# Key bias of the global heads inside the low-query product, keys staged by DMA inside SBUF, and a reordered start of the attention slots

**Profile.** One profiled execution on the slowest core, in us unless ns is written; L12 is line 12 of the kernel. 1 busy time (PEld: TensorE's weight loads), 2 busy tenths in 40 slices (PEclk: granted clock), 3 DMA queues, 4 the chain that ended last, 5 costly groups with the idle time before them and its releaser, 6 DMA issues.

```text
span 382.8 us, 4878 instructions; the slowest of 8 cores (380.2 to 382.8 us)
## 1 busy us (share of the span) xinstructions
PE 361.6 (94%) x1738; PEld 293.4 (77%) x1738; DVE 300.5 (78%) x349; ACT 255.6 (67%) x365; POOL 60.8 (16%) x60
## 2 busy tenths in 40 slices
PE   7799999999999879999999999998989999999993
PEld 7588878888888678988777777866777888888872
DVE  4745623845786977877799999999989998899893
ACT  3557623745545987867767897574779767777771
POOL 1557500000050440000233008000220000000001
PEclk9899999999999999999999999999999999999998
DMA  7999710740341486544859999999999999999601
GB/s 188 310 333 329 265 58 0 243 143 0 110 155 65 121 280 214 211 164 166 279 190 286 230 334 343 329 344 330 324 331 332 341 326 316 341 343 338 222 1 55
DMA packets 25544, 88.91 MB, mean 232 GB/s; under 512 B 3240, under 2 KB 3496, under 8 KB 25512
## 3 DMA queue, kind: packets, MB, share of 16 engines
q1 hardware_dynamic: 24368, 84.93, 68.2%
q10 hardware_dynamic: 1152, 3.67, 3.2%
HBM read 88.06 MB, written 0.52 MB: 231 GB/s over the span
## 4 chain that ended last, share of the span: by engine, by line
PE 55%; DVE 26%; ACT 7%; issue 7%; DMA 4%; POOL 0%; SPq 0%; DVEq 0%; POOLq 0%; ACTq 0%
DVE w_lo L987 12%; PE acc L1448 8%; PE acc L1454 8%; PE acc L1451 7%; PE acc L1502 4%; PE acc L1496 4%; PE acc L1499 4%; PE wide L1431 3%; PE wide L1430 3%; PE wide L1436 3%; PE turn_ps L1546 3%; DVE fk L1062 2%; ACT fk L846 2%; DMA x_in<-in_x_blocks 2%; ACT w_hi L768 2%
## 5 line engine op out<-in xcount | busy, mean ns | idle before, releaser
L987 DVE TENSOR_TENSOR w_lo<-raw,w_hi 128x1024 fp32r<-128x1024 f32 x54 | 68.3, 1282 | 12.8 <-ACT w_hi L768 12.4
L987 DVE TENSOR_TENSOR w_lo<-raw_keys,w_hi 128x1024 fp32r<-128x1024 f32 x49 | 63.4, 1318 | 4.2 <-ACT w_hi L768 3.5
L768 ACT ACTIVATE w_hi<-raw 128x1024 fp32r<-128x1024 f32 x56 | 57.6, 1055 | 4.4 <-DMA raw<-in_weights 4.3
L768 ACT ACTIVATE w_hi<-raw_keys 128x1024 fp32r<-128x1024 f32 x50 | 51.5, 1057 | 0.6 <-PE acc L1454 0.6
L987 DVE TENSOR_TENSOR w_lo<-raw_heads,w_hi 128x1024 fp32r<-128x1024 f32 x24 | 28.2, 1218 | 1.3 <-ACT w_hi L768 1.1
L1448 PE MATMUL acc<-w_hi,hT_hi 128*128 128x512 f32 x88 | 28.7, 407 | 0.0
L1454 PE MATMUL acc<-w_lo,hT_hi 128*128 128x512 f32 x88 | 27.7, 396 | 0.0
L1451 PE MATMUL acc<-w_hi,hT_lo 128*128 128x512 f32 x84 | 26.5, 396 | 0.0
L399 PE MATMUL acc<-xg,w_hi 128*128 128x512 f32 x64 | 25.6, 399 | 0.0
L401 PE MATMUL acc<-xg,w_lo 128*128 128x512 f32 x64 | 25.2, 394 | 0.0
L400 PE MATMUL acc<-xg,w_hi 128*128 128x512 f32 x64 | 25.1, 392 | 0.0
(11 more groups left out here) (240 smaller groups left out, 863.9 us busy)
## 6 DMA issues: line engine op xcount, KB each, us to landing
raw<-in_weights SPq DMA_DIRECT2D x56, 512.0 KB, 8.7
raw_keys<-in_weights SPq DMA_DIRECT2D x50, 512.0 KB, 17.4
raw_heads<-in_weights SPq DMA_DIRECT2D x24, 512.0 KB, 17.5
raw_tail<-in_weights SPq DMA_DIRECT2D x10, 512.0 KB, 17.0
raw<-in_x_rows SPq DMA_DIRECT2D x8, 512.0 KB, 13.1
x_in<-in_x_blocks SPq DMA_DIRECT2D x5, 512.0 KB, 14.4
x_in<-in_x_blocks SPq DMA_DIRECT2D x6, 256.0 KB, 9.5
gates<-in_b_branch ACTq DMA_DIRECT2D x3, 512.0 KB, 7.6
```

The costliest lines, as they stand in the source:

```text
L768: act.activation(out, in_, ACT.Copy).then_inc(signal, 1)
L987: dve.tensor_tensor(out, whole, f32(high), ALU.subtract).then_inc(signal, 1)
```

**Old kernel.**

| | before |
|---|---|
| median of 3 runs (lowest, highest) | 398.19 us (387.04, 407.48) |
| the profiled execution: time | 384.63 us |
| its span on the slowest core (8 cores) | 382.8 us (380.2 to 382.8) |
| mean granted TensorE clock by core | 0.982 to 0.995 |
| busy: PE, DVE, ACT, POOL | 361.6, 300.5, 255.6, 60.8 us |
| PE busy in 120 to 130, 130 to 140, 140 to 150 us | 8.81, 8.25, 8.44 us |
| mean share of the DMA engines in those three stretches | 0.24, 0.83, 0.93 |
| the same in 150 to 160, 160 to 170, 170 to 180 us | 0.40, 0.52, 0.47 |
| PE busy in 200 to 383 us, with the DMA share there | 171.66 us, 0.88 |

**Reference program.**

```python
# D_MODEL = SEQ = 1024, 8 global ("fox") heads of 64, 8 window heads, 4 memory heads, 256 memory rows
h = rmsnorm(x, g_mix_pre)
fq, fk, fv, flog, sq, sk, sv, mq, glog = split(h @ w_in)
logf = log_sigmoid(flog + b_fgate)
cum = cumsum(logf, axis=seq)
# global heads, causal in blocks of 128 queries
sc = einsum('bqhd,bkhd->bhqk', q, k) * 64 ** -0.5
sc = where(key <= query, sc + cum_q - cum_k, -inf)      # cum_q drops out of the softmax
y_fox = (softmax(sc) @ v) @ w_o_fox
...                                                      # window heads, memory heads, merge gates
x = x + rmsnorm(merged @ w_out, g_mix_post)
x = x + rmsnorm(swiglu(rmsnorm(x, g_ffn_pre)) @ w_ffn_out, g_ffn_post)
```

**Modification.** The key bias goes into the partitions that were idle in the second product: fq_lo holds the selecting vector in the other half, and the moving operand becomes a side tile (one for even heads, one for odd), with the head's high keys in the half of its own and the bias in the other. The third product is gone. A DMA issued by ScalarE copies the high keys of each head (64 partitions, 4 KB each) from fk into its side tile, two heads ahead, after the exponentials of the unit; the bias reaches the even tile by one more copy. The units go through the heads as 1, 0, 3, 2, 5, 4, 7, 6, and each waits for the low keys of its own pair of heads only. The first maximum stands ahead of the window keys' low parts; the conversions of the memory's two blocks move from ahead of the window keys into the first unit; the split of the weight after the last key block moves ahead of the last key conversion; the first memory block gets a raw place of its own, outside the ring; k_raw and a part of it serve the memory keys in place of rstd_rows.

```diff
@@ -63,7 +63,8 @@
 POOL_PIECES = (29, 32, 35)
 ACC = 3
 SCALE = {"fox": HD ** -0.5, "swa": HD ** -0.5, "mem": MD ** -0.5}
-UNITS = [("fox", h) for h in range(HEADS)] + [("swa", kv) for kv in range(2)] + [("mem", 0)]
+FOX_ORDER = (1, 0, 3, 2, 5, 4, 7, 6)
+UNITS = [("fox", h) for h in FOX_ORDER] + [("swa", kv) for kv in range(2)] + [("mem", 0)]
 BRANCHES = ("fox", "swa", "mem")
 GAINS = ("g_mix_post", "g_ffn_pre", "g_ffn_post")
 
@@ -215,19 +216,25 @@
             for h in range(2):
                 g = self.group()
                 self.add("k", b, h, g, w)
+                if (b, h) == (3, 1):
+                    self.refill(w, lag=0)
                 self.add("k_keep", b, h, g)
                 if (b, h) == (0, 0):
                     self.turn("fq")
-            self.refill(w, lag=0)
+                if (b, h) == (1, 0):
+                    self.add("stage", 0)
+            if b < 3:
+                self.refill(w, lag=0)
             if b in (1, 2):
                 for t in range(2):
                     self.add(("mem_norm", "mem_scale")[b - 1], t)
         self.add("x_read")
-        for t in range(2):
-            self.add("mem", t)
-
-
-        self.put_all(self.pieces_of("skv", "skv", 2, lambda g, w: [("skv_keep", g, w)]))
+        self.add("stage_bias")
+        self.add("stage", 1)
+
+
+        window, (piece, self.window_keep, refill) = self.pieces_of("skv", "skv", 2, lambda g, w: [("skv_keep", g, w)])
+        self.put_all([window, [piece, refill]])
         sq = self.pieces_of("own", "sq", 4, lambda g, w: [("q_keep", "sq", g, w)])
         memk = []
         for pair in range(2):
@@ -339,12 +346,16 @@
 
         def softmax():
             self.add("exp", u)
+            if u + 2 < HEADS:
+                self.add("stage", u + 2)
             self.add("norm", u)
             self.fill()
             self.add("scale", u)
 
         self.add("score", u)
         self.add("max", u)
+        if u == 0:
+            self.add(*self.window_keep)
         if u == 2:
             self.turn("sk")
             self.turn("sq")
@@ -356,6 +367,8 @@
         for n, piece in enumerate(pieces):
             if n == 0 and u > 0:
                 softmax()
+            if u == 0 and n in (1, 2):
+                self.add("mem", n - 1)
             self.put(piece, lag=REFILL_LAG if u >= EARLY_UNITS or n < len(pieces) - 1 else None)
             if (u, n) == (9, 1):
                 self.turn("mq")
@@ -413,10 +426,12 @@
     in_ring = [item for item in loads if item[0] not in ("x_t", "tables")]
     place = {item: n for n, item in enumerate(in_ring)}
     heads_places = [RAW_SLOTS + HEADS + n for n in range(len(HEADS_FROM))]
-    opened = {("w", w): RAW_SLOTS + head for head, w in enumerate(KEYS_FROM)}
+    opened = {("w", w): RAW_SLOTS + head for head, w in zip(FOX_ORDER, KEYS_FROM)}
     opened.update({("w", w): at for w, at in zip(HEADS_FROM, heads_places)})
     tail_places = [heads_places[-1] + 1 + n for n in range(len(TAIL_FROM))]
     opened.update({("w", w): at for w, at in zip(TAIL_FROM, tail_places)})
+    mem_place = tail_places[-1] + 1
+    opened["mem_t", 0] = mem_place
 
     slots, uses, before = [], [], []
     ring, content = list(range(RAW_SLOTS)), {}
...
@@ -459,13 +475,17 @@
 
 
     queries = ExitStack()
-    rstd_rows = sb("rstd_rows", [P, S], on=queries)
-    key_bias = sb("key_bias", [P, S], F32R, on=queries)
-    sel = sb("sel", [P, HEADS], F32R, on=queries)
+    norm_rows = ExitStack()
+    rstd_rows = sb("rstd_rows", [P, S], on=norm_rows)
+    norm_rows.close()
+
+    even_side = sb("even_side", [P, S], F32R, on=queries)
+    odd_side = sb("odd_side", [P, S], F32R, on=queries)
     q_nat = sb("q_nat", [P, HALF], on=queries)
     fq_hi = sb("fq_hi", [P, HEADS, P], F32R, on=queries)
     fq_lo = sb("fq_lo", [P, HEADS, P], F32R, on=queries)
     k_raw = sb("k_raw", [P, 2, HALF], on=queries)
+    mem_rows = k_raw[:, 1, 0:N_MEM]
 
     queries.close()
     gains = sb("gains", [P, 3, D])
@@ -487,6 +507,9 @@
     fk = sb("fk", [P, HEADS, S], F32R, on=keys)
     keys.close()
     raw_keys = sb("raw_keys", [P, HEADS, PIECE], on=room)
+    first_memory = ExitStack()
+    raw_mem = sb("raw_mem", [P, PIECE], on=first_memory)
+    first_memory.close()
     room.close()
 
     room2 = ExitStack()
...
@@ -751,8 +777,8 @@
                 sp.wait_ge(scored, len(UNITS) - 2)
                 sp.wait_ge(km_lo_done, 2)
                 sp.wait_ge(turned, made("mq"))
-            elif slots[n] >= RAW_SLOTS:
-                sp.wait_ge(scored, slots[n] - RAW_SLOTS + 1)
+            elif RAW_SLOTS <= slots[n] < mem_place:
+                sp.wait_ge(scored, FOX_ORDER.index(slots[n] - RAW_SLOTS) + 1)
             source = {"w": d["weights"], "x_nat": d["x_rows"], "mem_t": d["mem_blocks"], "mem_nat": d["mem_rows"]}[kind]
             sp.dma_start(slot_of(item), source[i]).then_inc(raw_loaded[slots[n]], 16)
         for h in range(2):
@@ -773,7 +799,24 @@
         act.dma_start(small[:, g_pre_at], d["small"][:, g_pre_at]).then_inc(scale_loaded, 16)
 
         for kind, *a in steps:
-            if kind == "split":
+            if kind == "stage_bias":
+
+                act.wait_ge(bias_ready, 1)
+                act.wait_ge(k_hi_done, 8)
+                act.wait_ge(k_lo_done, 8)
+                act.wait_ge(mem_scaled, 2)
+                act.dma_start(f32(even_side[HD:2 * HD, :]), f32(odd_side[0:HD, :])).then_inc(even_bias, 16)
+            elif kind == "stage":
+                u, = a
+                n = UNITS[u][1]
+                own = slice(HD * (n % 2), HD * (n % 2 + 1))
+                act.wait_ge(k_hi_done, 2 * (n // 2) + 2)
+                if u == 0:
+                    act.wait_ge(bias_cleared, 1)
+                if u >= 2:
+                    act.wait_ge(scored, u - 1)
+                act.dma_start(f32((even_side, odd_side)[n % 2][own, :]), f32(fk[own, n, :])).then_inc(staged[n % 2], 16)
+            elif kind == "split":
                 w, = a
                 act.wait_ge(*loaded(("w", w)))
                 if w >= SPLIT_SLOTS:
@@ -797,7 +840,6 @@
                     copy(ident_r[:], const("ident"), ready)
                     copy(tri_r[:], const_early("tri"), ready)
                     copy(band_r[:], const_early("band")[:, ::CHUNK], ready)
-                    copy(sel[:], const("sel"), ready)
                     act.wait_ge(wf_ready, 1)
                     copy(wf[:, :, 0:HEADS], const_early("w_flog").rearrange("p (k h) -> p k h", k=KD), wf_hi_done)
             elif kind == "v_keep":
...
@@ -913,6 +955,8 @@
                     last.then_inc(turn_hi, 1)
                     continue
                 target = turn_target(name)[0]
+                if name == "p0_0":
+                    act.wait_ge(mem_lo_done, 2)
                 if name[0] == "p" and int(name[1:].split("_")[0]) >= 1:
                     act.wait_ge(pv_done, int(name[1:].split("_")[0]))
                 if name[0] == "u" and int(name[1:]) >= 2:
@@ -940,11 +984,12 @@
             elif kind == "mem_rows":
                 g, = a
                 act.wait_ge(rows_done, 3)
-                copy(rstd_rows[:, 0:N_MEM], acc[:, g % ACC, 0:N_MEM], acc_freed[g % ACC])
+                act.wait_ge(k_lo_done, 8)
+                copy(mem_rows, acc[:, g % ACC, 0:N_MEM], acc_freed[g % ACC])
             elif kind == "memk_keep":
                 pair, g, w = a
                 act.wait_ge(*freed(g))
-                copy(km_hi[:, 2 * pair:2 * pair + 2, :].rearrange("p a n -> p (a n)"), k_raw[:, pair, :], km_hi_done)
+                copy(km_hi[:, 2 * pair:2 * pair + 2, :].rearrange("p a n -> p (a n)"), k_raw[:, 0, :], km_hi_done)
             elif kind == "memv_keep":
                 ga, w = a
                 act.wait_ge(*used(w))
@@ -998,9 +1043,7 @@
         dve.memset(ones[:], 1.0).then_inc(ready, 1)
 
         dve.memset(f32(wf[:]), 0.0).then_inc(wf_ready, 1)
-        dve.memset(f32(key_bias[:]), 0.0).then_inc(bias_cleared, 1)
-
-        dve.memset(f32(fq_lo[:]), 0.0)
+        dve.memset(f32(odd_side[:]), 0.0).then_inc(bias_cleared, 1)
 
         for kind, *a in steps:
             if kind == "split":
@@ -1019,6 +1062,11 @@
                     dve.wait_ge(wf_hi_done, 1)
                     low(wf[:, :, 32:32 + HEADS], const_early("w_flog").rearrange("p (k h) -> p k h", k=KD),
                         wf[:, :, 0:HEADS], wf_ready)
+                    dve.wait_ge(small_loaded, 16)
+                    for odd in range(2):
+                        other = slice(HD * (1 - odd), HD * (2 - odd))
+                        dve.tensor_copy(fq_lo[other, odd::2, :],
+                                        const("sel")[other, odd::2].unsqueeze(2).to_broadcast([HD, HEADS // 2, P]))
                     dve.wait_ge(sinks_loaded, 16)
                     dve.tensor_scalar(sink_raw[:], sink[:], 1.0 / SCALE["swa"], None, ALU.mult).then_inc(sink_ready, 1)
             elif kind == "v_keep":
...
@@ -1173,13 +1221,15 @@
                 pair, g, w = a
```

(34 more changed lines are left out.)

**Estimate beforehand.** It took TensorE, nearly full from 125 to 178 us, as the bound: 3.7 + 1.2 + 1.5, about 6.4 us, of which 5 kept; 384.6 less 5 gives about 379.5 us. It predicted 380 us, range 374 to 394.

**After the run.** Run time went up by 2.0%.

The change made the kernel slower: 394.31 us median of 4 runs (393.36 to 394.78). The ratio to the kernel before is 1.0195, 95% interval 1.0157 to 1.0234, over the undisturbed runs of both (two of the four of before, 387.04 and 386.24 us, are such). The profiled execution took 394.54 us, its cores 386.1 to 392.7 us.

A forecast was written before the change was run, and what follows sets the result against it.

The forecast's parts named there:

- The memory conversions are only moved, and 1.5 us of TensorE's gaps between 126 and 138 us are won: First unit: the conversions' 2.35 us are moved, not removed, so 1.5 us of TensorE's gaps count as won.
- The weights come earlier through the freed ring slot: Around the first unit, 126 to 138 us: a freed ring slot brings weights earlier, counted within the 1.5 us won.
- Sixteen products at 0.23 us each are 3.7 us: Scores on TensorE: sixteen removed products of 128 by 512, worth 0.23 us each from start to start, give 3.7 us.
- TensorE is nearly full: From 125 to 178 us: TensorE busy 8.3 to 8.8 of 10 us around the first units, full behind them.
- The closed issue idle gives 1.2 us, and the first maximum ahead of other work lets the exponentials start 2 us earlier: First unit: no wait for the last pair's low keys closes 1.2 us; exponentials start some 2 us earlier.
- A copy inside SBUF has two slots and lands in time: Nine added copies of 256 KB: a head's copy has about two slots, some 12 us, and should land in time.
- The way to the other side: 130 to 150 us: copies queue among weights, four to six units wait 2 to 4 us each; about 395 us; slower 0.10.
- The stretch behind the attention passes a shift on as it is: From 200 us on, DMA at 0.88: the stretch starts earlier as a whole and keeps 5 us of gain or more.

**Why the prediction was wrong.**

It forecast a gain (380 us, range 374 to 394); the kernel took 394.31 us and was 1.95% slower. The main cause is one reordering: the conversion of the second memory block was moved into the first attention unit while the block still held a slot of the ring through which all weights are loaded. Put alone into the kernel before, the late conversions make it 2.4% slower (395.66 us); with them back early in the changed kernel, its ratio to before falls from 1.0195 to 0.9967.

- **The memory conversions are only moved, and 1.5 us of TensorE's gaps between 126 and 138 us are won.** This is the step that failed. It priced the move by the 2.35 us of work and forgot what the work releases. The loads are issued in one order, each after the content before it in its slot is used up; the block's low part ended at 140.2 us, the issuer had stood for 20.5 us, and the split of the weight for that slot, the next thing behind the conversion in ScalarE's order, waited 7.8 us for a transfer that could be asked for only then. From the maximum of the first unit's scores to that of the second the kernel takes 16.0 us instead of 7.3 (medians of the cores). With the two blocks' roles exchanged, so that the one late conversion held no slot, that distance was 9.2 us; with both early it was 8.1.
- **The weights come earlier through the freed ring slot.** One block did leave the ring, but the other held its slot until 140.2 us, where the kernel before had released both by 128.8 us, and the DMA engines' share in 130 to 140 us fell from 0.83 to 0.23. In the kernel before with the late conversions alone it was 0.00.
- **Sixteen products at 0.23 us each are 3.7 us.** The 0.23 us held: with the bias in the low-query product and nothing else reordered, the distances of scores from unit 3 to 7 shrink by 0.47 us each on core 0. What failed is the count of eight heads, for which it took TensorE as nearly full: the scores of units 1 to 3 start when an exponential ends, so their distances give little (0.1, 0.0 and 0.2 us in the medians, with the products left out and nothing put in their place), and four distances give 1.9 us at most. That kernel gained 2.4 us as a whole (0.9937), with its first maximum 1.0 us earlier. "TensorE is nearly full" was read from busy time: 8.3 to 8.8 of 10 us around the first units is where it wasn't the bound. Products of 512 columns start 0.23 us apart at full granted clock here, and 0.43 us apart while it was low. The Trainium skill ("TensorE: Matmul & The Clock Gate", the section "Wait — 56ns, not 53.3ns?") gives 215.7 ns from start to start for 512 columns at 2.4 GHz and 426.7 ns at 1.2 GHz. The trace agrees within 8%.
- **The closed issue idle gives 1.2 us, and the first maximum ahead of other work lets the exponentials start 2 us earlier.** The scores of unit 0 do start 1.0 us earlier after the opening (61.4 against 62.4 us), but the first maximum doesn't (67.5 against 67.4). In the changed kernel ScalarE waits 2.8 us for TensorE to release a split slot, VectorE 2.6 us for ScalarE, and the maximum stands behind both. There the memory conversions would have fitted into this wait: with them back early the first maximum comes at 67.4 us all the same. In the kernel before they did cost something there: with them alone made late, the first maximum came 1.5 us earlier, and the next 8.3 us later from it.
- **A copy inside SBUF has two slots and lands in time.** It did: with only the bias moved and the copies added, TensorE's largest wait for one was 0.34 us on any core, and with all copies in place and early conversions the kernel was no slower than before (0.9967).
- **The way to the other side** named about 395 us, near the measured time, through copies that queue among the weights. That is chance: the time was met by another mechanism, and the copies had no part in it. The measured time lies 0.3 us above the range.
- **The stretch behind the attention passes a shift on as it is.** This held within a microsecond: from the eighth maximum on every kernel takes 195.9 to 196.8 us, at a DMA share near 1.0 for most of it. It passed on a loss instead of a gain; the 196.8 us are those of the kernel without the bias product, which was the furthest ahead.

How long the held-back load took differs by core. On four cores it landed 3.2 to 3.4 us after its issue, on the other four 5.6 to 6.2 us after. The four slower ones are those that came to it some 2.5 us later, and every core issued its next loads right behind it, so its own followers don't tell the two groups apart. That the later cores' load met the loads of the earlier ones is likely, but it wasn't tested. The Trainium skill ("SBUF — State Buffer", the section "The DMA setup-cost knee") fits a transfer as 2 us plus its bytes at 436 GB/s, which is an estimate of 3.2 us for 512 KB. The first four cores agree, the other four don't.

Over all its runs the median core took 389.4 us in the changed kernel, 381.8 us with the conversions early and 382.1 us before. So with the loss taken away, the rest of the change is worth 0.3 us on the median core, and by the medians of the stages in one trace of each 0.4 us. The 1.3 us by which the time of the slowest core is shorter is for the most part a smaller spread of the cores. What stays open is why the 1.2 us gained between the first and the eighth maximum don't show in full, and where the long openings come from (63.7 to 68.3 us on the worst core of the four kernels with the side tiles, 62.8 to 63.0 in the three without, one execution each).

**What to carry to other kernels.**

Before a consumer of a loaded buffer is moved later, ask what its buffer's release lets start, and how many instructions later that load is needed; the work's own duration is the smaller part of the price. In a ring with loads issued in order, one late release stops every load behind it, even with other slots free: a long wait of the issuer and a DMA share that falls to nothing, ahead of a wait for data, show it. And products taken off TensorE are worth their start-to-start time only in those rounds whose start isn't waiting for another engine.

**What the runs showed of the hardware.**

A low granted clock cost little here, but not nothing. On core 6 of the changed kernel the granted clock was 0.83 in 130 to 140 us and 0.72 in 140 to 150, while PE was busy for only 5.28 and 4.61 us of the ten, and products of 512 columns then started 0.43 us apart, which is the 1.2 GHz level. From second to third maximum the kernel took 4.9 us all the same, as against 5.0 before, because other engines set that distance. From the second to the eighth maximum its cores took 40.1 to 41.3 us, most on core 4, where the low stretch lasted until 156.5 us; with the conversions early all took 40.1 us, at full granted clock for nearly all of it. In the kernel before, the four cores with a low stretch of 3.4 us around 141 us took 42.1 to 42.4 us for these six distances, and the four without one 41.7 us.

Copies inside SBUF of 256 KB over 64 partitions landed in 4.2 to 7.3 us in the medians of two kernels, and in 2.9 us for the bias copy, at a time when the weights were not moving. The issue of one took 0.47 to 0.61 us on ScalarE's queue:

```profile
127.46 0.47 ACTq L808 DMA_DIRECT2D even_side<-odd_side  x1
127.97 0.61 ACTq L818 DMA_DIRECT2D even_side<-fk  x1
128.68 1.06 ACT L794 ACTIVATE w_hi<-raw 128x1024 fp32r<-128x1024 f32 x1 [2.82 <-PE acc L1508]
```
